# Two-layer trunk on one core: splits moved to VectorE, routing rearranged, first gather and last norm moved across the branch

### Which function is being tuned?

```python
for layer in range(DEPTH):
    u = rms_norm(h, mix_norm_g[layer])
    proj = u @ w_in[layer]
    ...
    h = h + mixed @ w_out[layer]
    u = rms_norm(h, ffn_norm_g[layer])
    if layer % 2 == 0:
        h = h + swiglu(u, ffn_w_gate[i], ffn_w_up[i], ffn_w_down[i])
    else:
        h = h + moe_swiglu(u, moe_router[i], moe_w_gate[i], moe_w_up[i], moe_w_down[i])
return rms_norm(h, final_norm_g)

def moe_swiglu(h, w_router, w_gate, w_up, w_down):
    logits = jnp.einsum('bsd,de->bse', h, w_router, preferred_element_type=jnp.float32)
    top_val, top_idx = lax.top_k(logits, TOP_K)
    gates = jax.nn.softmax(top_val, axis=-1)
    ...
```

### What does the change do?

The rests of the rows and of the projection's tiles are subtracted on VectorE instead of GpSimd, at fixed places among the mixers' work, and ScalarE rounds the tiles at places given by a table; the first five tiles of the second layer are rounded and (as far as they are split there) subtracted before the layer's rows are scaled. The router's logits are taken from the rows before the norm, with the norm's weights multiplied into the router; the norm's sum of squares is taken per token (a column), and the token's scale is applied when the transposed rows leave PSUM. The gathers of the first pair of experts stand ahead of the branch, the last norm and the final scaling stand inside it, the last expert's results are released by halves and scattered into four banks, and the output is stored in four parts instead of two.

```diff
@@ -78,6 +78,9 @@
 SPLIT_UNIT = [next(u for u, unit in enumerate(UNITS) if n in unit) for n in SPLIT]
 NSP = len(SPLIT)
 HIGHS = 5
+EARLY = 2
+ROUND_AFTER = {0: (5, 6), 1: (7, 8), 2: (9, 10), 3: (11,), 4: (12,), 6: (13, 14, 15), 8: (16, 17), 10: (18, 19),
+               11: (20, 21)}
...
-            for i in range(2):
-                sp.wait_ge(S("final_rows"), 4 * i + 4)
-                sp.dma_start(out[:, 4 * i:4 * i + 4, :], uT[:, 4 * i:4 * i + 4, :]).then_inc(S("stored"), 16)
-            sp.wait_ge(S("stored"), 32)
+            for i in range(4):
+                sp.wait_ge(S("final_rows"), 2 * i + 2)
+                sp.dma_start(out[:, 2 * i:2 * i + 2, :], uT[:, 2 * i:2 * i + 2, :]).then_inc(S("stored"), 16)
+            sp.wait_ge(S("stored"), 64)
...
-                for i in range(4):
-                    pool.wait_ge(S("u_rounded"), 4 * l + i + 1)
-                    nc.gpsimd.tensor_tensor(*(x[:, 2 * i:2 * i + 2, :].rearrange("p k t -> p (k t)")
-                                              for x in (u_low, uT, u_high)), ALU.subtract).then_inc(S("u_split"), 1)
-                for n in range(NSP):
-                    pool.wait_ge(S("tile_rounded"), l * NSP + n + 1)
-                    nc.gpsimd.tensor_tensor(split_tile(l, SPLIT[n], ring_low), split_tile(l, SPLIT[n], ring),
-                                            tile_high[:, n % HIGHS, :, :], ALU.subtract)\
-                        .then_inc(S("tile_split"), 1)
...
@@ -854,29 +851,39 @@
                     dense_down(c)
             def route():
+
+                for k in range(KB):
+                    pe.wait_ge(S("h_summed"), 8 + k // 2 + 1)
+                    if k == 0:
+                        pe.wait_ge(S("router_scaled"), 1)
+                    for t in range(NT):
+                        last = mm(bank[4 + t][:, 0:NE], hT[:, k, t * P:(t + 1) * P], rts[:, k, :], start=(k == 0),
+                                  stop=(k == KB - 1))
+                last.then_inc(S("logits_done"), 1)
+
                 for t in range(NT):
                     for k in range(KB):
-                        if t == 0:
-                            pe.wait_ge(S("ffn_u_rows"), KB + k + 1)
-                        last = mm(bank[6][:, t * NE:(t + 1) * NE], uT[:, k, t * P:(t + 1) * P], rts[:, k, :],
-                                  start=(k == 0), stop=(k == KB - 1))
-                last.then_inc(S("logits_done"), 1)
...
+                        if t == 0 and k % 2 == 0:
+                            pe.wait_ge(S("sq_ready"), 12 + k // 2 + 1)
+                        last = mm(bank[2][:, t:t + 1], uT[:, k, t * P:(t + 1) * P], ones[:, 0:1], start=(k == 0),
+                                  stop=(k == KB - 1))
+                last.then_inc(S("norm_summed"), 1)
+
+                pe.wait_ge(S("routed"), 1)
+                mm(bank[3][:, 0:NE], C("before"), sel[:, 0, :], start=True, stop=True)
+                mm(bank[3][:, NE:2 * NE], ones, sel[:, 0, :], start=True, stop=False)
+                mm(bank[3][:, NE:2 * NE], C("before"), sel[:, 1, :], start=False, stop=True)
+                mm(bank[3][:, 2 * NE:3 * NE], ones, sel[:, 0, :], start=True, stop=False)
+                mm(bank[3][:, 2 * NE:3 * NE], ones, sel[:, 1, :], start=False, stop=True)\
+                    .then_inc(S("queues_done"), 1)
+
...
+                pe.wait_ge(S("hg_ready"), 1)
+                for i, b in enumerate(UTOK_BANKS):
+                    h, t = i // 2, i % 2
+                    for k in range(4):
+                        last = nc.tensor.transpose(bank[b][:, k * P:(k + 1) * P], hg[:, 4 * h + k, t * P:(t + 1) * P],
+                                                   ident)
                     last.then_inc(S("utok_done"), 1)
...
+            def gather(i, j):
+
+                pe.wait_ge(S("pick_ready"), i + 1)
+                if i == 0 and j % 4 == 0:
+                    pe.wait_ge(S("utok_low_ready"), j // 2 + 2)
+                if j >= 2:
+                    pe.wait_ge(S("x_ready"), KB * i + j - 1)
+                elif i:
+                    pe.wait_ge(S("h_added"), 4 * (2 * i - 1))
+                b = j % 2 if i else 2 + j % 2
+                for k in range(2):
+                    at = (j // 2 * 2 + k) * P
+                    for t in range(NT):
+                        last = mm(bank[b][:, k * 2 * CAP:(k + 1) * 2 * CAP], utok[j % 2][:, t, at:at + P],
+                                  picks[i % 2][:, t, :, :].rearrange("p e s -> p (e s)"), start=(t == 0),
+                                  stop=(t == NT - 1))
+                last.then_inc(S("gather_done"), 1)
...
                     for b in range(2):
                         for x, y in ((0, 0), (0, 1), (1, 0)):
                             last = mm(bank[6 + b][0:CAP, :], hcol[:, par, x, :], w[y][:, b * 512:(b + 1) * 512],
                                       start=(c % ET == 0 and x + y == 0), stop=(c % ET == ET - 1 and x == 1),
                                       skip_group_check=True)
-                    last.then_inc(S("down_done"), 1)
...
+                        if c == NM - 1:
+                            last.then_inc(S("last_down"), 1)
+                    if c < NM - 1:
+                        last.then_inc(S("down_done"), 1)
...
-                        pe.wait_ge(S("yrow_ready"), e + 1)
-                    if j >= 2:
+                    if j % 2 == 0:
+                        pe.wait_ge(S("yrow_ready"), 2 * e + j // 2 + 1)
+                    if j >= 2 and e + 1 < NE:
                         pe.wait_ge(S("h_added"), 4 * e + j - 1)
+                    b = j % 2 if e + 1 < NE else j
                     for i in range(2):
                         k = 2 * j + i
                         for x in (yrow_high, yrow_low):
-                            last = mm(bank[j % 2][:, i * T:(i + 1) * T], x[0:CAP, k * P:(k + 1) * P], gT[0:CAP, :],
+                            last = mm(bank[b][:, i * T:(i + 1) * T], x[0:CAP, k * P:(k + 1) * P], gT[0:CAP, :],
                                       start=(x is yrow_high), stop=(x is yrow_low))
                     last.then_inc(S("scatter_done"), 1)
...
                 out_block(l, 6)
                 out_block(l, 7)
-                norm(2 * l + 1)
                 if l == 0:
+                    norm(1)
                     dense_mixer()
                 else:
                     route()
+                    for j in range(KB):
+                        gather(0, j)
                     pe.wait_ge(S("routed"), 2)
                     most = pe.value_load(countI[0:1, 0:1], min_val=0, max_val=T)
                     with pe.If(most < CAP + 1):
                         gathered_experts()
+                        norm(4)
                     with pe.Else():
+                        norm(4, 3)
                         spread_weights()
                         channel_mixer(NM, MRING, "moe", 0, FT)
-            norm(4)
+                        norm(5, 4)
         @block.scalar
...
             def norm_std(n):
-                if 0 < n < 4:
+                if 0 < n < 3:
                     squares(n)
+                if n == 2:
+                    for i in range(EARLY, HIGHS):
+                        round_tile(1, i)
                 act.wait_ge(S("norm_summed"), n + 1)
                 link(a(std[:, :], norm_bank(n)[:, 0:T], ACT.Ln, scale=1.0 / D, bias=epsr[:, 0:1]))
                 a(rstd[:, :], std[:, :], ACT.Exp, scale=-0.5).then_inc(S("std_ready"), 1)
...
-                    a(tile_high[:, n % HIGHS, :, :], split_tile(l, SPLIT[n], ring), ACT.Copy)\
-                        .then_inc(S("tile_rounded"), 1)
+            def round_tile(l, n):
+
+                loaded(act, LAYER0[l] + CHUNK_OF[SPLIT[n]])
+                if n >= HIGHS:
+                    act.wait_ge(S("proj_done"), l * NU + SPLIT_UNIT[n - HIGHS] + 1)
+                elif l:
+                    act.wait_ge(S("gate_up_done"), FT)
+                    if n == HIGHS - 1:
+                        act.wait_ge(S("act_ready"), FT)
+                a(tile_high[:, n % HIGHS, :, :], split_tile(l, SPLIT[n], ring), ACT.Copy)\
+                    .then_inc(S("tile_rounded"), 1)
             def take(l, u):
                 take_bank(l, u)
...
                 for u in range(4):
                     take(l, u)
                 act.wait_ge(S("wag_mixed"), l + 1)
...
+                if l == 0:
+                    norm_std(1)
...
                             dense_round_down(c + 1)
+                    for n in range(EARLY):
+                        round_tile(1, n)
...
             round_weights(1)
-            act.wait_ge(S("routed"), 1)
-            for t in range(NT):
-                last = a(lgt[:, t, :], lgt[:, t, :], ACT.Exp, bias=nmax[:, t:t + 1])
-            last.then_inc(S("logit_exp"), 1)
+            squares(3)
+            act.wait_ge(S("norm_summed"), 4)
+            link(a(std[:, 0:NT], bank[2][:, 0:NT], ACT.Ln, scale=1.0 / D, bias=epsr[:, 0:1]))
```

(174 more changed lines are left out.)

106 lines of the change are left out of this document (51 added, 55 removed).

### What does the profiler show before the change?

How to read it: one execution, slowest core, us unless ns; L and a number is a source line. 1 busy time by engine, 2 the same in 40 slices (tenths; PEclk the granted TensorE clock), 3 DMA queues, 4 the chain that set the end, 5 groups by cost and what they waited for, 6 DMA issues and landing times.

```text
span 1784.3 us, 29337 instructions
## 1 busy us (share of the span) xinstructions
PE 1673.2 (94%) x11806; PEld 1503.6 (84%) x11806; DVE 1260.9 (71%) x1746; ACT 1008.6 (57%) x1585; POOL 167.5 (9%) x137
## 2 busy tenths in 40 slices
PE   5987997999799889799999999999999999999996
PEld 4766877999696688698999999999999999999995
DVE  6723526555345164378898899888998988998985
ACT  3533214443333311267777777777777777777774
POOL 5442200000263140000000000000000000000000
PEclk8997999999999889889999999999999999999998
DMA  6331022445433100459999999999999999999991
GB/s 225 142 123 43 1 71 107 177 176 184 170 112 138 71 1 36 177 182 369 364 350 343 351 359 367 360 351 335 357 353 365 356 350 341 363 363 361 351 365 46
DMA packets 40670, 430.79 MB, mean 241 GB/s; under 512 B 4912, under 2 KB 5040, under 8 KB 5728
## 3 DMA queue, kind: packets, MB, share of 16 engines
q1 hardware_dynamic: 40496, 428.89, 64.0%
q0 software_dynamic: 48, 0.13, 0.1%
HBM read 427.95 MB, written 1.05 MB: 240 GB/s over the span
## 4 chain that ended last, share of the span: by engine, by line
PE 90%; DVE 4%; ACT 2%; POOL 2%; issue 1%; DMA 0%; SPq 0%; DVEq 0%; ACTq 0%
PE bank L910 36%; PE bank L924 17%; PE bank L824 7%; PE bank L467 6%; PE bank L835 4%; PE bank L756 3%; PE bank L454 3%; POOL ring_low L414 2%; PE bank L437 1%; PE bank L989 1%; PE bank L550 1%; DVE uT L1459 1%; PE bank L564 1%; PE bank L939 1%; PE bank L969 1%
## 5 line engine op out<-in xcount | busy, mean ns | idle before, releaser
L910 PE MATMUL bank<-w_high,x_low 128*96 128x256 f32 x1792 | 502.6, 280 | 0.0
L910 PE MATMUL bank<-w_high,x_high 128*96 128x256 f32 x1792 | 501.6, 280 | 0.0
L1846 DVE TENSOR_TENSOR ring_low<-ring,w_high 128x1024 fp32r<-128x1024 f32 x256 | 301.4, 1218 | 26.4 <-ACT w_high L1362 25.5
L910 PEld LDWEIGHTS bank<-w_high,x_high 128*96 128x96 f32 x1792 | 290.9, 162 | 15.8
L910 PEld LDWEIGHTS bank<-w_high,x_low 128*96 128x96 f32 x1792 | 290.4, 162 | 0.0
L910 PE MATMUL bank<-ring_low,x_high 128*96 128x256 f32 x1024 | 288.2, 281 | 0.0
L1362 ACT ACTIVATE w_high<-ring 128x1024 fp32r<-128x1024 f32 x256 | 256.2, 1054 | 0.0
L1846 DVE TENSOR_TENSOR lent_low<-lent,w_high 128x1024 fp32r<-128x1024 f32 x192 | 225.6, 1215 | 9.3 <-ACT w_high L1362 9.3
L910 PE MATMUL bank<-lent_low,x_high 128*96 128x256 f32 x768 | 215.6, 281 | 0.0
L1362 ACT ACTIVATE w_high<-lent 128x1024 fp32r<-128x1024 f32 x192 | 192.4, 1056 | 0.0
L910 PEld LDWEIGHTS bank<-ring_low,x_high 128*96 128x96 f32 x1024 | 166.2, 162 | 8.7
(11 more groups left out here) (314 smaller groups left out, 3180.4 us busy)
## 6 DMA issues: line engine op xcount, KB each, us to landing
ring<-in_moe SPq DMA_DIRECT2D x128, 1536.0 KB, 8.5
lent<-in_moe SPq DMA_DIRECT2D x96, 1536.0 KB, 8.5
ring<-in_ffn SPq DMA_DIRECT2D x22, 1536.0 KB, 6.5
ring<-in_w_in SPq DMA_DIRECT2D x18, 1536.0 KB, 6.3
ring<-in_w_out SPq DMA_DIRECT2D x4, 1536.0 KB, 6.3
ring<-in_w_out SPq DMA_DIRECT2D x2, 1024.0 KB, 4.8
cst<-in_const SPq DMA_DIRECT2D x1, 1360.5 KB, 9.2
ring<-in_w_in SPq DMA_DIRECT2D x2, 576.0 KB, 3.5
```

The lines of the kernel that those rows point to most:

```text
L910: last = mm(bank[4 + par][0:CAP, 0:2 * P], x_parts[e // 2 % 2][x][:, 4 * q + k, e % 2, :], w[y], start=(q + k + x + y == 0), stop=(q == 1 ...
L1846: tt(half(low_slot(c % MRING), q), half(slot(c % MRING), q), w_high[:, c % 2, q, :], ALU.subtract).then_inc(S("low_ready"), 1)
```

### How long did it take before?

| what | value |
|---|---|
| median time of three runs | 1783.69 us |
| the profiled execution, its time | 1786.13 us |
| its span in the trace | 1784.3 us |
| TensorE matmul, busy | 1673.2 us (94%) |
| VectorE busy | 1260.9 us (71%) |
| ScalarE busy | 1008.6 us (57%) |
| GpSimd busy | 167.5 us (9%) |
| share of the chain that ended last: TensorE, VectorE, ScalarE, GpSimd | 90%, 4%, 2%, 2% |
| TensorE waits for the split tiles of GpSimd (up to 700 us) | 27.0 us in 6 waits |
| TensorE waits for the ScalarE copy of the attention's transposed weights | 19.1 us in 12 waits |
| VectorE busy between 15 and 90 us | 63.5 us |
| scaling of eight row blocks, in the routing | 3.25 us |
| granted TensorE clock, whole span | 0.963 |

### What did the forecast say?

TensorE was taken to set the time nearly everywhere, with gains only at four seams where it idles; 7 + 3.5 + 3 + 3 - 4 + 3 + 8.5 = 24 us, giving about 1760 us, range 1751 to 1771.

### Faster or slower?

Run time went down by 1.7%.

The changed kernel takes 1753.29 us (median of four runs, 1752.54 to 1753.83) against 1783.15 us for the kernel before: a ratio of 0.9832, 95% interval 0.9814 to 0.9849, so 29.9 us less. In the two profiled executions the span went from 1784.3 to 1751.1 us, 33.2 less; some 3 us of that is chance, as the profiled execution of the kernel before took 1786.13 us, 3 more than its median. What follows is read from these two traces.

What follows compares the result with a forecast made beforehand.

Steps and rivals of the forecast that it cites:

- Layer starts: Start of both layers: TensorE waits less for rows and tiles GpSimd split; 7 us gained in the second, 3.5 in the first.
- small waits: Later in both layers: TensorE's waits for split tiles go away, some 3 us.
- the stated way to the other side: 44 tile splits, about 54 us of VectorE work, delay recurrence and attention inputs 15 us per layer: about 1790 us; slower 0.02.
- Mixers: Both layers: rounding leaves the attention steps, gaining 3 us; three tiles ahead of the decay's sigmoid and scan cost 4 us.
- decay path: Both layers: three tiles rounded and split just ahead of the decay's sigmoid and scan, which TensorE awaits; minus 4 us.
- Routing: Last residual to first expert chunk: logits start 6 us earlier, first chunk at about 763.5 instead of 766.55; 3 us gained.
- the branch's entry: Between gathers and first chunk: the entry, hidden before, now costs as much as the 2.65 us exit.
- End: After the last expert result: halves, four banks, norm inside the branch and smaller last store; 8.5 us gained.
- The four stores: End of the kernel: a smaller last store, counted within the 8.5 us gain without a size of its own.

### Why was the prediction right, and where its steps were wrong?

The prediction was 1760 us, 24 us less, within 1751 to 1771; measured were 1753.29 us against 1783.15, 29.9 us less. The direction and the range held; that the time fell inside the range owes something to errors of opposite sign, as the terms below show. Terms are compared with the two traces, which lie 33.2 us apart.

The main cause of the measured gain is that the row and tile subtractions no longer run on GpSimd: with them put back there, and everything else as changed, the span was 15.4 us longer (1766.5 against 1751.1), nearly half of the 33.2. The new order of logits and norm is the second (8.0 us longer when undone alone), the norm inside the branch the third (4.8 us). Tiles rounded inside the attention again cost 3.7 us of the span, though its two stretches lost 9.1; the clock elsewhere gave most of the difference back.

Layer starts, predicted 7 and 3.5 us plus 3 us of small waits: right. They gave 6.9 and 3.9 us (the second of these is good to about 2 us, by traces of the same program), and the 3.1 us of small waits for split tiles are gone. The prediction took this for a slow engine and a slowed row scaling. The run with the splits back on GpSimd shows how far the second half reaches: a VectorE instruction of this stage that has both inputs in SBUF (the cores' main on-chip memory) and meets a GpSimd subtraction waits it out (2.83 us instead of 0.69), while one with an input from PSUM (where TensorE puts its results) keeps its 0.68 us. In that run VectorE had 52 instructions fewer and was busy for 1267.3 us instead of 1258.6. That is why taking them over did not raise VectorE's busy time, and why the stated way to the other side, 54 us of new VectorE work, did not come about. The Trainium skill, page "SBUF — State Buffer", section "SBUF: two separate sides", says that VectorE instructions with two SBUF inputs and a reading GpSimd instruction take one port pair as an exclusive lock, the second blocking until the first ends; the traces agree, with 2.71 and 2.83 us beside subtractions of 2.4 to 2.8 us.

Mixers, predicted 3 us gained in the attention and 4 us lost on the decay path in both layers together: both terms were far too small, and their errors cancel in part. The attention gave 7.8 and 6.1 us (41.56 and 39.94 us down to 33.80). The prediction counted waits for ScalarE, which fell by 3.0 us in each layer (6.2 to 3.2), and left out that the projections behind them ran at the slow clock: 16 matmuls took 7.94 us before and 5.37 after. The windows from 120 to 130 us, before and then after, have the granted clock in the third column from the end:

```profile
120.00:130.00 10.00, 9.94 (x26) 5.79 (x27) 1.79 (x6) 1.38 (x6) 3.42 (x2) 0.66 0.00 0
```

```profile
120.00:130.00 10.00, 9.37 (x53) 6.90 (x52) 2.42 (x10) 2.84 (x10) 0.00 (x0) 1.00 0.30 107
```

With three tiles rounded inside the attention again, the waits came back in both layers (2.9 us in the first), but the slow clock only in the second. The decay path cost 3.4 us in the first layer and 5.1 in the second (the lead falls from 6.1 to 2.7 and from 16.7 to 11.6 us), 8.5 instead of 4, and another 1.7 us in the first layer right behind it. With the three tiles taken off this path alone, 6.8 us of waits and 1.4 us of slow clock behind them went away, so the term was real and twice as large as forecast; 1.6 us of the second layer's loss stayed, and have another cause, which is open.

Routing, predicted 3 us: the mechanism held, the size did not; it gave 8.3 us. The gathers began 16.6 us after the residual, where about 18.8 was forecast, because the logits took 3.74 us for 32 matmuls against 6.07, with 0.8 us of idle time ahead of them. With the order of logits and norm put back alone they took 6.87 us and the span was 8.0 us longer. The stretch from the first gather to the first chunk was 0.9 us shorter, again by the clock. And the branch's entry was priced at 2.65 us after its exit; it costs 0.6 us at most: with the gathers moved inside the branch the first chunk stood 5.7 instead of 6.4 us behind their start, and the span stayed at 1751.1 us. Leaving the branch is dearer: with the last norm behind it TensorE idled 2.20 us ahead of the norm's matmuls. The Trainium skill, page "Advanced Engine Details and Errata", section "Control Flow Timing", gives about 108 ns for a compare-and-branch; the entry does not contradict this, and of the 2.20 us at the exit it would be a small part. Another 2.0 us came in the chunks, of which no term was made; 1.3 us of it is the first chunk at the full clock (48 matmuls in 5.79 us against 7.08).

End, predicted 8.5 us: 7.0. Read from the two traces, the halves gave 0.7 us up to the first product of the last result. Its 16 matmuls took 1.3 us less, 0.3 of it a wait for a free bank and the rest the clock, as the second eight ran at 0.41 us each before and at 0.28 after. The idle time of 2.65 us behind the branch is gone, and the norm's matmuls took 3.72 us instead of 6.59. The four stores, counted as a gain, gave none: from the final scaling to the end it is 6.6 us against 6.3.

The step that failed, then, is one in three places, the attention, the routing and the first chunk: TensorE's work was priced at the durations of before wherever a wait ahead of it went away or its order changed. The second is the decay path's term, 4 us where the waits alone took 6.8. The granted clock shows the first. These are windows of the routing, two of the kernel before and then two of the changed one:

```profile
745.00:747.00 2.00, 2.00 (x14) 2.00 (x13) 0.00 (x0) 0.11 (x1) 0.00 (x0) 0.62 0.96 412
...
746.00:768.00 22.00, 16.44 (x75) 15.90 (x75) 12.57 (x40) 7.76 (x15) 0.00 (x0) 0.50 0.26 110
```

```profile
724.00:726.00 2.00, 2.00 (x12) 2.00 (x12) 1.86 (x12) 0.00 (x0) 0.00 (x0) 0.52 1.00 424
...
738.00:760.00 22.00, 21.19 (x162) 19.58 (x162) 18.87 (x27) 16.31 (x28) 0.00 (x0) 1.00 0.27 91
```

Before, the granted clock was 0.50 (1.2 GHz) from 746 to 768 us, up to and into the first chunk; after, it was 0.50 from about 724 to 737 us and 1.00 (2.4 GHz) from 738 us on, so most of the gathers and the whole first chunk ran at full speed. The Trainium skill, page "TensorE: Matmul & The Clock Gate", section "What's actually happening", says the clock is at half rate after idleness and released by activity. The traces agree with the release: the clock rose while TensorE worked, at 738 us and, before, at 769 us. They do not show idleness ahead of these two falls: in the changed kernel TensorE counted as busy all the time from 720.16 us to the fall at 724 us, with the logits' matmuls of 8 columns and then the sums' of one column.

What stays open: why the clock of the first layer's attention stayed full although the same 2.5 us wait stood in it again, why the clock fell in the routing while TensorE was busy, and why the exit of a branch costs 2.2 us and its entry 0.6 at most.

### What carries over to other kernels?

Before giving GpSimd elementwise work, look at what VectorE does beside it: a 2.6 us GpSimd subtraction held each VectorE instruction with both inputs in SBUF that met it about as long, so moving 44 of them to VectorE cost it no busy time. When a wait ahead of matmuls goes away, forecast the matmuls behind it at either clock, as the slow clock went in most of the places here but not in all. Place added work by the chain of waits: three roundings and subtractions ahead of a scan made TensorE wait 6.8 us longer, and behind the scan no longer wait was seen.

### What did the runs show of the hardware that was not expected?

Leaving a branch held TensorE for 2.2 us, while entering it cost 0.6 us at most (5.7 us from the first gather to the first chunk with the entry ahead of both, 6.4 with it between them). The slow clock is not tied to one wait: with the same rounding of two tiles (1.99 us) put back ahead of ScalarE's copy, the second layer's 16 matmuls took 7.07 us and the first layer's 5.37. Nor does it need one: in the changed kernel's routing it came at 724 us, while TensorE was counted as busy.
